# The causal convolution of four channel tiles, all of it on VectorE

## What was changed

All four channel tiles now take the way of tiles 0 and 1. The matmuls with `DW`, their weights, the load of them (128 x 1024 float32, cast to bfloat16 on the way) and the choice `NCV` are gone. The accumulator of the input projection is read twice by ScalarE for every channel tile (the copy to `XL`, and the last tap with the bias). The strings of orders are new for all five engines, since TensorE has 16 units of work fewer and VectorE 32 more.

```diff
-NCV = 2
...
 PE_ORDER = (
-    "ttaddddccchhhcichihicihchiioeifpfooeeglgkekcbfplhrbrpigjodgdboobpfkclcphojhcokopilchdipocfphodhfpipolkgiepicqgoo"
...
+    "ssaddddccchhcihhicichihcieihnnfifoeegnkogjejcokqhbbqfigngnddkbnbjofconcohnncjkhiohonconohfnicdfidhijgkcioehpnngi"
...
-    cvp, cvd = [p for p in us if p[1] >= NCV], [p for p in us if p[1] < NCV]
...
-    pe = [ada, tr, zqk, row("zv"), row("zg"), row("zx"), row("zl"), ss, bc, row("cv", cvp), row("gr"), row("gi"), sel,
+    pe = [ada, tr, zqk, row("zv"), row("zg"), row("zx"), row("zl"), ss, bc, row("gr"), row("gi"), sel,
...
-           row("zg"), row("c2", cvd), row("c1", cvd), row("cv"), row("gi"), row("s1"), row("s2"), row("s3"), sel,
+           row("zg"), row("c2"), row("c1"), row("cv"), row("gi"), row("s1"), row("s2"), row("s3"), sel,
...
     def xl_free(w, n, i):
 
-        if xl_before(n, i)[1] < NCV:
-            w.wait_ge(d_lru, ("t0",) + xl_before(n, i))
-        else:
-            w.wait_ge(p_w, wn("cv", *xl_before(n, i)))
+        w.wait_ge(d_lru, ("t0",) + xl_before(n, i))
...
-            elif k == "cv":
-                w.wait_ge(a_w, wnum["zx", n, i])
-                w.wait_ge(d_lru, ("head", n, i))
-                w.wait_ge(ld_dw, 0)
-                for jj in range(4):
-                    o = e.matmul(wb(st)[:, :], DW[:, (i - NCV) * 4 + jj, :], XL[:, i % 2, jj:jj + 512], start=(jj == 0), stop=(jj == 3))
-                o.then_inc(p_w.sem, p_w.tick(wnum[st]))
...
-                if i < NCV:
-                    e.activation(XL[:, i % 2, 3:515], wb(st)[:, :], AF.Copy).then_inc(a_lru.sem, a_lru.tick(("xl", n, i)))
-                else:
-                    e.activation(XL[:, i % 2, 3:515], wb(st)[:, :], AF.Copy).then_inc(a_w.sem, a_w.tick(m))
-            elif k == "cv" and i < NCV:
+                e.activation(XL[:, i % 2, 3:515], wb(st)[:, :], AF.Copy).then_inc(a_lru.sem, a_lru.tick(("xl", n, i)))
+            elif k == "cv":
                 m = wnum["zx", n, i]
                 w.wait_ge(d_lru, yl_before(n, i))
                 e.activation(LS[i % 2]["XC"], W[m % 3][:, :], AF.Identity, bias=PAR[:, P_CONVB + i:P_CONVB + i + 1],
                              scale=PAR[:, P_CONVW + i * 4 + 3:P_CONVW + i * 4 + 4]).then_inc(a_w.sem, a_w.tick(m))
-            elif k == "cv":
-                w.wait_ge(p_w, m)
-                w.wait_ge(d_lru, yl_before(n, i))
-                e.activation(LS[i % 2]["XC"], wb(st)[:, :], AF.Identity, bias=PAR[:, P_CONVB + i:P_CONVB + i + 1]) \
-                    .then_inc(a_w.sem, a_w.tick(m))
...
-                if i < NCV:
-                    t = {"c2": 2, "c1": 1, "cv": 0}[k]
...
+                t = {"c2": 2, "c1": 1, "cv": 0}[k]
+                w.wait_ge(a_lru, ("xl", n, i))
+                if t == 2:
+                    e.tensor_copy(TL[:, i, 0:3], XL[:, i % 2, 512:515]).then_inc(d_lru.sem, d_lru.tick(("tail", n, i)))
                     w.wait_ge(a_w, wnum["zx", n, i])
-                    e.tensor_copy(TL[:, i, 0:3], XL[:, i % 2, 512:515]).then_inc(d_lru.sem, d_lru.tick(("tail", n, i)))
-                    w.wait_ge(a_w, m)
+                w.wait_ge(d_lru, ("t%d" % (t + 1), n, i))
+                e.scalar_tensor_tensor(XC, XL[:, i % 2, t:t + 512], PAR[:, P_CONVW + i * 4 + t:P_CONVW + i * 4 + t + 1], XC,
+                                       ALU.mult, ALU.add).then_inc(d_lru.sem, d_lru.tick(("t%d" % t, n, i)))
+                if t:
+                    continue
+                w.wait_ge(d_lru, ("t0", n, i))
                 for g in ("gr", "gi"):
                     w.wait_ge(p_w, wn(g, n, i - 1) if i else wn(g, n - 1, 3))
                 e.tensor_copy(XCB, XC).then_inc(d_lru.sem, d_lru.tick(("xcb", n, i)))
...
-                e.dma_start(out=DW[:].rearrange("p a b -> p (a b)"), in_=dwc_d[:, :]).then_inc(ld_dw.sem, ld_dw.tick(0))
```

More of the change, by code:

```diff
@@ L92 @@
-ACT_ORDER = (
[L93 to L98, removed]
@@ L99 @@
-DVE_ORDER = (
[L100 to L106, removed]
+    "ssaddddccchhcihhicichihcieihnnfifoeegnkogjejcokqhbbqfigngnddkbnbjofconcohnncjkhiohonconohfnicdfidhijgkcioehpnngi"
@@ new lines @@
+    "pojgcphonnkopgfoeicnohppknnofnnjopeioeocchonndnhjokcipnnhoicocdhooinncnnohfodhodinnocicohinnohjgioonneifolnneopm"
+    "nnoognoponnkopnnjookpnognnoeeofnnoogocnnchocjnnhooilfkonnoddhnniopocokonncmpjoinnhopnnhoopconnoicnnoohfnnhoodnno"
+    "ofnniooconnhoijkonnoidionnklogonnoponnomgpjoonnpnnoogonnopoonnepeonnofonnopnnooglpoonneojnnoennoofomnnopknoconno"
+    "hjnookgnongnoofnnoonionnogonnoennoogonnoconnhoconnohconnkofojonnpohnniocnnojoponikophonnfconnopohnnofinoojkcieid"
+    "ohcdnnihdjndkeoeoiconndhppicocpnnofhdonhcnnipohocjdonnoihgifkcieohpcjonnpidnhpkofpoeionnggonngcoopkfhonneojeipon"
@@ new lines @@
+    "ndojonkcnnohcpphonnoicconnohhicnnodfhociofnoicnohinnhocojnnhikeoidionnjoldgokopmfnnggonnoponnegoopnnoeponnokeodn"
+    "nloconnhofonnocphnnojiccmoodnnohjcoinnopoonnhpkpnnoohicidonnhofoonnconnoifonnhoconnhokijonnoginnoioeoldjnnoponnk"
+    "mopnnoopeonnofoonnlpnognnooennoopjnnomofkonnopnnopoonnjonoponnokenongoonnoonnogonnonoonnoonnoonnnoononoonnoonnop"
+    "nnooponnoonnoonnoponnonoonnoonnoonpoorrrrrrrr")
+ACT_ORDER = (
+    "aaaannnnccccbbbbbabbdmamegegddfimhfjdhjbikaaegffcmmciamehbgmjbmabhijmmkbmegbcegcahfibmdmafjhmjfbkmiafegdmbmmmieg"
+    "hdmmjdabbmmchijmbkmbbmcmmbmegmcamcmbbmmhafmmdegmjmdlmmfmmimmmhjmifkdmmdemgfmabmbmbhmmemgicmcjmambimmblhjmmkmmbmm"
+    "bmmegmmcmmegmmbmmhmimcmmiammflmmjfhmmjammfmmkmdmmdmemmgmmfammdmmhdjmmegmmlimbmmhmijfmmkmmfmmmmegmmafmmdfmmbmmbmm"
+    "abmmiegmmhmmjbmmhjmikmmbegmmammegmihbdcabjcmchcmdimjdabkcmmbbmaegmcmbmmbhcjmfmegibadbhjmkcmiemgdmmafmffbmiemgdmh"
+    "djmmchmijbmkbmmambbmmbcmegmbegmbmammbhmidmcjhmmjcfiklammegfmmfmdfmmmdmidmcmmbmmmmegbhmbjlbmcmmhbmmjmmikmbmcmmemm"
+    "gmmbemmgbmmimmhfjmdmhcmmjmmlikmmdmmegmmmmmfdmmhjmmelimmgmmmhmmjmmkmmmmimmdmmfmmmmmmmmfmmmmmmmmmmmmmmmmmmmmmm")
@@ new lines @@
+DVE_ORDER = (
+    "bbccbcbcazzzzfgffgghfjighfighfhgbjfhghlchmnuobmlljinkuoklcpufjpwgdqdwrbshqbmckcnkorddjbsucfmngofufpgughbpiqqgfrs"
+    "hcmrfnshogjhmbujnkchfoglviihkbvupkcfvqgjrvspkeuhmlqnfbgovrvscuvelmhnlfgofubgjiiphfvgpqhuffcrghsfgjqumngbhochfigf"
+    "hiugrhksbhljtulmvikncuovvevekpjpuqilrsqlrmkbnfogfufgjhcstmnugohvpfifjpvhiugviqvqgrsfhfgrubgmsncouhmjfghnohhutbkv"
+    "ckupvbpcvvkjqeleuvqrlsivmnkouvtlrlsmnupbovfgjqukckrshmbjpukclkqfgnorfsbgufminvopghjcfjvhupvgqqrsrmfngsvbohcimhfi"
+    "hlnpguefojgbheciulpuhlbfcguqvvhrfuqsfvgrmugnbofhvgiufsjchjgihkumhfnglovfpbjuhvcqgvrsvpmlnhuqikrkkofusvgeebmlnhjl"
+    "uovcfgppufvgvqrbhffggiucqhsfrsigjmhfnouhfghjgmnfbgihoulhhctkpuivqrsbimnkckvlopukejvlveqrlutgfsmfgvnhufpfogjihfug"
+    "vvvgphqfhuqrrgssmhfnujgofgmnihjikhuholtvppiuvvqlrsqmtvujnkolvrspmunovvvqurupkluqrsksuvuvuvvxxxyxy")
@@ L107 @@
 POOL_ORDER = (
-    "aaaabecbcbcabcbbccabcfdhgdhdbcfagaddhgbacbhcdggbcdbacgbcdbcghghabcdadbchdgbcgbchgdabcgdbcbcgbacdbcbcedgadhgahgdd"
-    "bcgbcdhggabcdhbgcdbbcdcabgcbcdhdgaghgdagddggadbgchhddbcbggcbdhahcabcbcdgabcdgbchhddgabcgddgbcgdbgcadbcbcgdgbachh"
-    "bcdgadbcaggdghdhgbcbcdbcbcbdgcbbdccagbchhdadggadbcdbgcgbcdgbchbhdcgbdbcgcbcdhghgddgddghdghgddggdggdgii")
+    "aaaafbcbcbcbecbcbacbcddgagdhhbcgeaadagdbdchhgfdbcabcbcbacbcdhgahggdbcadbgcdbghcbhcdbgacdbgbccabgcdbcbcdgghadgdhg"
+    "dabcbcdhbgdchbcgdbcagbdcbcggbcdagdghhadgdhdhdgbacdggabdgbagccbhdhcbabccgdbcdagbcdhdghgabcdgdbcbdgcagdbcgbdcbghch"
@@ L111 @@
+    "gabcdgdgbacdhdhbcbdacgbggbcdcbcbbccdbcgahdhagdgdgdbcgbcdhhbcbcbgdcgbdcbgcbcdghhdggdhgdhdggdgdgddggdgii")
 SP_ORDER = (
-    "faacaaaecceafbfccbaccdabedcaebacddbacebcceadebabcccdcecccadcdeabceaccbdcedcbabedecdbeccaadbabebcacdccaccedcadecc"
-    "fbecdacbedbcbacbccedcaceabdaebdbdccecedcdgeccceccddceeccccdccdcecegcdddddd")
+    "aacfeaacfceaabfcacbacbdabdcecedbaccaedeabbccbdcdacccaeccbeccabdedecccabcdbedeaabbaccccdedeaddbeabcccacccebbacdfe"
+    "acdebadbcdcccecdceabbcacceabdcecbddcceecdccdegeccccdedecdcccdceegcccdddddd")
@@ L171, in build_program @@
     wout_d = nc.dram_tensor("w_out", [D, D], F32, kind="ExternalInput").ap()
-    dwc_d = nc.dram_tensor("dwc", [128, 512 * (4 - NCV)], F32, kind="ExternalInput").ap()
     out_d = nc.dram_tensor("out", [ntok, D], F32, kind="ExternalOutput").ap()
@@ L195, in build_program @@
     PT = sb("PT", [128, 2, 1024], BF16)
-    DW = sb("DW", [128, 16 - 4 * NCV, 128], BF16)
     WBD = sb("WBD", [128, 8, 128], BF16)
@@ L266, in build_program @@
     win_v = win_d.rearrange("(k p) n -> p k n", p=128)
-    ld_par, ld_con, ld_wbd, ld_dw = sig("ld_par", 16), sig("ld_con", 16), sig("ld_wbd", 16), sig("ld_dw", 16)
+    ld_par, ld_con, ld_wbd = sig("ld_par", 16), sig("ld_con", 16), sig("ld_wbd", 16)
     ld_ada = [sig("ld_ada%d" % i, 16) for i in range(8)]
@@ L285, in build_program @@
     g_rstd, g_rsc, g_rs, g_tri, g_con, g_y, g_a2, g_ra = (sig("g_" + k) for k in ("rstd", "rsc", "rs", "tri", "con", "y", "a2", "ra"))
-    every = [p_t0, a_tm, d_tm, ld_par, ld_con, ld_wbd, ld_dw, ld_adg, ld_wo, ld_gate, st_g1, p_w, p_qk, p_pv, p_oz, a_par, a_w, a_sq, a_lru,
```

(20 more changed lines are left out.)

## What the kernel has to compute

```python
def hybrid_layer(x, c, ...):                       # x (16, 2048, 1024) float32
    shift, scale, gate = jnp.split(jax.nn.silu(c) @ w_ada + b_ada, 3, axis=-1)
    h = rms_norm(x, norm_g) * (1.0 + scale[:, None, :]) + shift[:, None, :]
    xl, gl, q, k, v, ga = jnp.split(h @ w_in, cuts, axis=-1)      # six parts of 512 columns
    xl = causal_depthwise_conv(xl, conv_w, conv_b)                # 4 taps, 512 channels
    y_lru = rg_lru(xl, lru_wa, lru_ba, lru_wi, lru_bi, lru_lambda) * jax.nn.silu(gl)
    q, k = rms_norm(q_heads, q_norm_g), rms_norm(k_heads, k_norm_g)   # 8 heads of 64
    y_att = moba_attention(q, k, v) * jax.nn.silu(ga)   # own block of 256 and the best 3 before it
    return x + gate[:, None, :] * (jnp.concatenate([y_lru, y_att], axis=-1) @ w_out)
```

## The kernel as it stood

| | |
|---|---|
| measured time, median of 3 runs | 796.46 us (795.68 to 797.06) |
| the profiled execution | 799.21 us, its slowest core's span 797.7 us |
| cores | 790.1 to 797.7 us, mean granted TensorE clock 0.980 to 0.995 |
| TensorE (PE) | 722.6 us busy, 91% |
| ScalarE (ACT) | 555.7 us busy, 70% |
| VectorE (DVE) | 523.1 us busy, 66% |
| GpSimd (POOL) | 358.0 us busy, 45% |

### One profiled run, no edit

The page is one execution under the profiler, slowest core; times in us unless marked ns, Lnnn a source line. Parts: engine busy times, 40 slices in busy tenths (PEclk is TensorE's granted clock), DMA queues, the critical chain, the costliest instruction groups (busy, mean ns, idle before and its releaser), DMA issues.

```text
span 797.7 us, 20029 instructions; the slowest of 8 cores (790.1 to 797.7 us)
## 1 busy us (share of the span) xinstructions
PE 722.6 (91%) x6551; PEld 379.4 (48%) x6656; DVE 523.1 (66%) x1122; ACT 555.7 (70%) x737; POOL 358.0 (45%) x361
## 2 busy tenths in 40 slices
PE   0377999999999999999999999999999999999886
PEld 0333444444554555555555545444554555555443
DVE  0113787977777877756468868778878568844334
ACT  2132478666878778788899775667787678878871
POOL 9007257545663364421315667535762365312122
PEclk9997899999999999999999999999999999999998
DMA  8999868152345211254301531663033305011124
GB/s 163 180 175 177 131 120 199 47 149 44 98 103 142 62 62 58 71 148 122 97 6 26 142 90 49 186 149 80 28 98 106 90 32 120 32 33 60 35 67 163
DMA packets 68572, 78.56 MB, mean 98 GB/s; under 512 B 46068, under 2 KB 52340, under 8 KB 68472
## 3 DMA queue, kind: packets, MB, share of 16 engines
q1 hardware_dynamic: 58472, 62.07, 28.4%
q0 software_dynamic: 10000, 15.21, 13.0%
HBM read 65.19 MB, written 16.79 MB: 103 GB/s over the span
## 4 chain that ended last, share of the span: by engine, by line
PE 77%; DMA 7%; ACT 5%; issue 5%; DVE 3%; POOL 3%; SPq 0%; DVEq 0%; ACTq 0%; POOLq 0%
PE W L447 24%; PE W L576 12%; PE W L470 11%; PE OB L563 8%; PE S L536 8%; DMA WI<-w_in 4%; PE S L542 4%; ACT PT L696 3%; PE W L481 2%; DMA YA<-Y 2%; PE W L489 2%; PE W L494 1%; POOL RSC L982 1%; PE W L460 1%; PE W L435 1%
## 5 line engine op out<-in xcount | busy, mean ns | idle before, releaser
L696 ACT ACTIVATE PT<-S 128x1024 bf16<-128x1024 f32 x224 | 222.6, 1022 | 39.2 <-PE OB L563 18.9
L447 PE MATMUL W<-HT,WI 128*128 128x512 bf16 x945 | 230.1, 387 | 5.1 <-DVE SM L767 0.8
L994 POOL TENSOR_TENSOR PT<-PT,CB 128x512 bf16<-128x512 bf16 x64 | 78.7, 1229 | 217.2 <-ACT PT L692 217.2
L982 POOL TENSOR_TENSOR RSC<-SM 128x8 bf16<-128x8 f32 x64 | 114.8, 1794 | 94.2 <-DVE SM L767 89.1
L447 PEld LDWEIGHTS W<-HT,WI 128*128 128x128 bf16 x992 | 92.8, 99 | 104.1 <-issue 19.3
L563 PEld LDWEIGHTS OB<-KV,PT 128*128 128x128 bf16 x2176 | 91.3, 98 | 56.1 <-issue 32.1
L563 PE MATMUL OB<-KV,PT 128*128 128x65 bf16 x2176 | 110.6, 194 | 4.4 <-ACT PT L696 3.7
L470 PE MATMUL W<-WI,HT 128*128 128x512 bf16 x461 | 112.1, 386 | 1.4 <-issue 0.5
L536 PE MATMUL S<-QR,KV 64*128 64x256 bf16 (+1 forms) x1152 | 103.0, 267 | 5.8 <-ACT PT L696 4.3
L762 DVE COPY TMP<-W 128x512 f32<-128x512 f32 x64 | 43.9, 689 | 45.8 <-ACT SQ L627 43.5
L627 ACT ACTIVATE SQ<-W 128x512 bf16<-128x512 f32 x64 | 38.0, 597 | 45.2 <-PE W L447 33.2
(11 more groups left out here) (129 smaller groups left out, 1013.7 us busy)
## 6 DMA issues: line engine op xcount, KB each, us to landing
X<-x SPq DMA_DIRECT2D x62, 512.0 KB, 4.5
out<-X SPq DMA_DIRECT2D x30, 512.0 KB, 3.2
KV<-w_ada POOLq DMA_DIRECT2D x8, 512.0 KB, 24.0
WI<-w_in POOLq DMA_DIRECT2D x4, 1024.0 KB, 58.1
WI<-w_in POOLq DMA_DIRECT2D x16, 128.0 KB, 35.7
KV<-w_ada POOLq DMA_DIRECT2D x2, 1024.0 KB, 14.1
WO<-w_out POOLq DMA_DIRECT2D x1, 2048.0 KB, 23.1
YA<-Y SPq DMA_TRANSPOSE x64, 3.3
```

The source lines that it names most:

```text
L447: o = e.matmul(wb(st)[:, :], WI[:, kt, ft * 128:(ft + 1) * 128], HT[:, n % 2, kt, :], start=(kt == 0), stop=(kt == 7))
L696: e.activation(PT[:, g % 2, :], S[g % 2][:, :], AF.Exp).then_inc(a_ex.sem, a_ex.tick(g))
L982: e.tensor_tensor(RSC[:, c:c + 8], sm(S_SSQS + c, S_SSQS + c + 8), bcast(sm(S_NHALF), [[0, 8]]), ALU.pow).then_inc(g_rsc.sem, g_rsc.tick(( ...
L994: e.tensor_tensor(p, p, bcast(TRI, [[0, 2], [0, 2], [1, 128]]), ALU.mult).then_inc(g_tri.sem, g_tri.tick(H))
```

## Forecast, written ahead of the run

The prediction took TensorE to set the time where the convolution runs. From 796.5 us it took 15.8 us of diagonal matmuls and added 2.5 us of new short waits: 783 us, between 776 and 792.

## Measured

About level: a run takes 0.26% more time than it did.

The changed kernel took 799.0 us (median) beside 796.76 us for the kernel before, which ran 16 times beside it: a ratio of 1.0026, interval 1.0017 to 1.0034. By this ratio it is 2.1 us slower.

What follows compares the result with a forecast made beforehand.

Steps and rivals of the forecast that it cites:

- Which engine bounds the kernel: Where the convolution runs, TensorE was said to set the time; nearly all 15.8 us of its diagonal matmuls on the path.
- VectorE's added work: In the convolution, 48 more products and sums on VectorE at 812 ns, 39.0 us, priced only as late releases of accumulators.
- late releases of accumulators: In the ring of three accumulators TensorE also needs for projections: new short waits, 2 to 3 us given back.
- The longer hold of the accumulator: Convolution input's accumulator, last two channel tiles, held until ScalarE's second read; within the 2 to 3 us of new waits.
- The strongest way to the other side: At 16 convolution units, VectorE's added 2.4 us each delays TensorE; half of 39.0 us biting gives 800 us; slower had 0.08.

## Afterwards

### Why the prediction was wrong

I forecast 783 us, between 776 and 792, faster at 0.88. Measured was 0.26% slower (0.17 to 0.34%), 799.0 beside 796.8 us.

**Which engine bounds the kernel: wrong, and the main cause.** I had read from TensorE's 91% busy time, and its 77% of the chain, that the 15.8 us of diagonal matmuls (16.5 us with the records that the row lacks) lay on the path almost whole. Shortening just these matmuls in the old kernel (16 columns of 512, each of the 16 units 0.78 us shorter, 12.5 us in all; each keeps 0.26 us that the change takes away too) brought 3.9 us (ratio 0.9951, interval 0.9932 to 0.9971). So only about a third of the freed time was on the path (2.3 to 5.4 of 12.5 us by the interval), and this is why there was so little to win. What the last 4 us of these matmuls and their 16 claims of an accumulator were worth, no run shows. In a stretch of 163 us full of attention, three shortened units freed 2.3 us and 0.26 us stayed. Followed in detail at one of the three, the freed 0.78 us turned into a wait of 0.37 us for VectorE's read of an attention accumulator and a wait for VectorE before the gate's product that grew from 0.17 to 0.37 us. Busy time had hidden this: TensorE was busy 162.0 of those 163 us before, and 160.5 after 2.3 us of its work there were gone, and the stretch was only 0.26 us shorter. The Trainium skill, in "Trainium Kernel Development and Optimization" under "Performance Expectations", says that matmul busy time is a bad metric for how close a kernel is to roofline, because matmuls are pipelined. The trace agrees in so far as a busy share of 99% did not tell how little there was to win.

**VectorE's added work: about the right size, and about the right cost.** I took 39.0 us for 48 products at 812 ns; the group grew by 37.2 us. I gave back 2 to 3 us for late releases of accumulators. With 25.4 us of this work taken out of the changed kernel, the time fell by 2.9 us. As the saving was so small, this alone takes back most of it. That it costs this by late releases, as I had it, was not traced.

**The orders: not in my sum.** I named the new strings of orders nowhere in it. They put the square of one x tile on ScalarE ahead of the read of a gate's accumulator, while the load of that tile couldn't start until VectorE, which comes to it at 139.4 us, had freed its buffer. The load then took 10.1 us where the median of such loads is 4.6, while the 2 MB of `w_out` were being loaded; at the median it would not have been waited for. On one core ScalarE stood 4.0 us and TensorE 3.3 us (1.2 to 3.3 us over the eight cores), and TensorE's next eight matmuls took 3.23 instead of 1.89 us, at a mean granted clock of 0.91 over those 20 us. That one unit moved three places back, with no work changed, brought 2.2 us (ratio 0.9998 beside 1.0026, intervals apart), and leaving out six such loads 2.9 us. The Trainium skill, in "PSUM — Partial Sum Buffer" under "Engine vs sequencer instructions", calls ScalarE's queue strict FIFO; the trace agrees, for the accumulator's read stands behind the blocked square though its own input had been ready since 147 us.

**The longer hold of the accumulator: no cost found.** I had named it as one source of new waits. With the accumulator let go at the copy for channel tiles 2 and 3, as in the old kernel, the time was 0.36% higher and not lower.

**The strongest way to the other side** was VectorE's in-order work coming back as waits, priced at 19.5 us against 15.8 us saved, which makes 800 us. That this is near the measured 799.0 us is luck: the shown sizes are 2.9 us for VectorE's work and 3.9 us for the saving.

The sum as measured: 3.9 us gained, 2.9 lost to VectorE's load and 2.2 to one misplaced unit make +1.2 us beside the +2.1 us seen. Each term has an interval of nearly 1 us or more. They were measured one at a time on different programs, the first for 12.5 of 16.5 us and the second for 25.4 of 37.2 us of work, and need not add up; what is left between them I leave open.

### What to carry to other kernels

Before counting the busy time of an engine as a saving, shorten that work alone in the old kernel and lay the two timelines side by side: here 12.5 us of TensorE's time were worth 3.9 us. An engine at 99% may only just keep step with the accumulators that others give back to it. One pair of traces isn't enough for the size: by the marks the same edit kept 2.3 us on one core and 5.9 us on another, and only the medians gave 3.9.

A fixed order written for another load needs a look at every wait for a load in it: a unit that can block should not stand ahead of one that lets another engine go on. One such unit cost as much as the whole change came out slower by. Look also at what else is being loaded at that moment: here a load of x met a load of 2 MB and took twice its usual time.

### What the runs showed that I had not expected

- Work that frees time does so by regimes: three units in attention kept 0.26 of 2.3 us, four units between 521 and 637 us some 2.4 of 3.1 us, on both cores looked at. Why the second stretch gives back so much more was not looked into.
- A wait on TensorE can cost more than its length, and its removal bring less. After the 3.3 us wait eight matmuls ran for 3.23 instead of 1.89 us, in 20 us whose mean granted clock was 0.91, so that part of them ran at the lower level, 1.2 GHz. With one unit moved and the wait gone the same 20 us had 1.00, all at 2.4 GHz. But on that core the clock then fell later, to 0.85 from 180 to 190 us, and over 100 us its mean was 0.97 both times; a lead of 4.3 us shrank to 1.5.
- A product and sum on VectorE takes 256 ns for 16 columns and 800 ns for 512, so working it on 16 columns takes only two thirds of its time away.
- The same change with the old kernel's orders, and the two added products put right before the third, took 850.9 us, 7% more, with 18.1 us of waits for the cast before the gates and a granted clock of 0.959 to 0.978. The placing of the added products was crude, but it shows that orders made for one division of the work don't carry over to another unchanged.
